# A decoder step on one core: TensorE's expert loop goes over rounds, up projections in 448-column products, VectorE set by set

## The chip, the cores and the metric

The program runs on one core of one Trainium2 chip. The metric is device time in microseconds (us) of one execution. The kernel before was timed in three executions and once more under the profiler. TensorE (PE) multiplies matrices into PSUM, VectorE (DVE) and ScalarE (ACT) work element by element, SyncE (SP) issues the weight loads, GpSimd (POOL) issues other transfers. Engines run side by side and wait for each other only at semaphores.

## The reference, cut to what matters

One inference step of a two-layer decoder, for a prompt of 256 tokens and 8 sample tokens together (264 tokens of 1024 numbers, all float32). The last sub-layer of the second layer is a mixture of eight SwiGLU experts, of which each token takes two:

```python
def swiglu(h, w1, w3, w2):
    return (jax.nn.silu(h @ w1) * (h @ w3)) @ w2

def moe(h, rw, rb, w1, w3, w2):
    ...
    top_v, top_i = lax.top_k(logits, TOP_K)
    gates = jax.nn.softmax(top_v, axis=-1)
    combine = jnp.sum(jax.nn.one_hot(top_i, N_EXPERTS, dtype=F32) * gates[..., None], axis=1)
    for e in range(N_EXPERTS):
        out = out + combine[:, e:e + 1] * swiglu(t, w1[e], w3[e], w2[e]).astype(F32)
```

For one expert `w1` and `w3` (the two up projections, "gate" and "up" here) are 1024 by 1792 and `w2` (the down projection) is 1792 by 1024, so an expert has 22.02 MB of weights and eight have 176.2 MB. A final norm follows.

## The kernel before

Everything ahead of the experts (the trunk) is written out straight and is the same in both kernels. Then the tokens are sorted to the experts. A round gives each expert 96 rows (`CAP`), in three sets of 32 (`SETS`). The kernel can make up to three rounds. With these inputs it makes one: eight expert passes.

TensorE's stationary operand is a set's 32 tokens by 128 inputs, which fills 32 of its 128 columns. So four products over four different ranges of weight columns go one beside the other (`c` or `d` from 0 to 3), each into its own 32 partitions of PSUM. I call four such products that start together a group. A float32 product has two records in the trace.

TensorE loops over pairs of experts (L1403, `pair`), two written out in the body, so the loop is gone through four times. An expert is six calls. `up_block(g, b)` (L1416) makes the gate (`g` 0) or up (`g` 1) projection of block `b` of `BLOCKS`: block 0 has 1024 hidden columns, in products of 256 columns, block 1 has 768, in products of 192. The order is gate block 0, up block 0, gate block 1, up block 1. Sets 0 and 1 share a PSUM bank, and set 2 of gate and up share another. `down_part` (L1435) makes the down projection in products of 256 columns, over the hidden columns of block 0 and then of block 1. It waits for `hid_ready`.

VectorE (L2354 and on) waits for the end of `up_block(1, b)`, multiplies SiLU(gate) by up for two sets (L2362) and for the third (L2364), transposes the block into `ehid` (L2367) and raises `hid_ready`. Block 0's part of that runs while TensorE is in block 1, block 1's while TensorE is in `down_part(0)`. Then it transposes the next expert's tokens (L2369). ScalarE makes the SiLU (L1697, L1699), copies the outputs (L1702), and issues the rows' transfers (L1682, L1706).

SyncE loads the weights (L577 to L620): 24 loads an expert (`CHUNKS`) into 16 slots (`MOE_RING`) that are used in turn. A load may start when TensorE has left the slot's last content (`expert_left`). The first 16 loads are issued in the trunk. An up load brings two inputs a partition times 1024 or 768 columns, which is two pieces of 4096 or 3072 bytes a partition. A down load brings 1024 or 512 KB.

Of the kernel before, what the change touches and what calls it, by code (L numbers as in the profile page):

```python
# [9 lines left out]
ALU = mybir.AluOpType  # L10
ACT = mybir.ActivationFunctionType
AX = mybir.AxisListType.X

P = 128
DM = 1024
# [13 lines left out]
SETS = 3  # L29
ML, XH = 256, 4  # L30
BLOCKS = ((0, 1024), (1024, 768))
DOWN = ((0, 2), (2, 2), (4, 2), (6, 2), (8, 2), (10, 2), (12, 1), (13, 1))
ET0 = BLOCKS[0][1] // P
# [219 lines left out]
def trunk_kernel(nc, w, consts, outs):  # L253
# [8 lines left out]
    with ctx:  # L262
# [7 lines left out]
        def sb(name, shape, dt=F32):  # L270
            return ctx.enter_context(nc.sbuf_tensor(name, shape, dt))
# [175 lines left out]
        tok = (R.take(SETS, BLOCKS[0][1] // 4), R.take(SETS, BLOCKS[1][1] // 4))  # L447
# [32 lines left out]
        rounds = sb("rounds", [P, 2], mybir.dt.int32)  # L480
# [60 lines left out]
        def _(sp):  # L541
# [34 lines left out]
            downs = [w["moe_w2"][0][:, f0:f0 + fn, :].rearrange("e (p t) n -> p e t n", p=P) for f0, fn in BLOCKS]  # L576

            def expert_load(e, j, s):

                pick = slice(e, e + 1) if isinstance(e, int) else bass.ds(e, 1)  # L580
                if j < 16:
                    (f0, n), q = BLOCKS[j // 8], j % 4
                    src, k = ups[j % 8 // 4][:, pick, 2 * q:2 * q + 2, f0:f0 + n], 2
                else:
                    f0, k = DOWN[j - 16]
                    b = int(f0 >= ET0)
                    src, n = downs[b][:, pick, f0 - b * ET0:f0 - b * ET0 + k, :], DM
                sp.dma_start(moe_view(s, k, n), src.rearrange("p e t n -> p (e t) n")).then_inc(moe_full[s], 16)

            def expert_left(p, i):  # L590

                h, j = i // CHUNKS, i % CHUNKS
                if j == CHUNKS - 1:
                    sp.wait_ge(sem("down_full"), p * 2 + (h + 1))
                elif j < 16 and j % 4 == 3:
                    sp.wait_ge(sem("gate_full" if j % 8 == 3 else "up_full"), p * 4 + (2 * h + j // 8 + 1))
                else:
                    before = sum(jj >= 16 or jj % 4 < 3 for jj in range(j + 1))
                    sp.wait_ge(chunk_done, p * 38 + (19 * h + before))
# [232 lines left out]
        def _(pe):  # L832
# [569 lines left out]
            pairs = pe.value_load(rounds[0:1, 0:1], min_val=NE // 2, max_val=3 * NE // 2)  # L1402
            with nc.Fori(0, pairs, engines=[mybir.EngineType.PE], hint_back_edge=True) as pair:  # L1403
                for h in range(2):
                    n = pair * 2 + h

                    def arrive(j):

                        i = h * CHUNKS + j
                        s = i % MOE_RING  # L1410
                        pe.wait_ge(moe_full[s], pair * 48 + (base_full[s] + 16 * (i // MOE_RING + 1)))

                    def weights(j, k, width):
                        return moe_view((h * CHUNKS + j) % MOE_RING, k, width)

                    def up_block(g, b):  # L1416

                        f0, fn = BLOCKS[b]
                        j0 = 8 * b + 4 * g
                        narrow = fn // 4  # L1420
                        for q in range(4):
                            arrive(j0 + q)
                            wv = weights(j0 + q, 2, fn)
                            for k in range(2):
                                for t in range(SETS):
                                    to, at = (3 * b + g, t * narrow) if t < 2 else (3 * b + 2, g * 256)
                                    for c in range(4):
                                        ins = mm(psum[32 * c:32 * c + 32, to, at:at + narrow], hg[:, h, 2 * q + k, 32 * t:32 * t + 32],  # L1428
                                                 wv[:, k, c * narrow:(c + 1) * narrow], start=(q == 0 and k == 0 and t != 1),
                                                 stop=(q == 3 and k == 1), skip_group_check=True)  # L1430
                            if q < 3:
                                ins.then_inc(chunk_done, 1)
                        ins.then_inc(sem("gate_full" if g == 0 else "up_full"), 1)

                    def down_part(part):  # L1435

                        j0 = 16 + 4 * part
                        pe.wait_ge(sem("hid_ready"), n * 2 + (part + 2))
                        for q, (f0, fn) in enumerate(DOWN[4 * part:4 * part + 4]):
                            arrive(j0 + q)  # L1440
                            wv = weights(j0 + q, fn, DM)
                            for f in range(fn):
                                for t in range(SETS):
                                    to, at = (6, t * 256) if t < 2 else (7, 0)
                                    for d in range(4):
                                        ins = mm(psum[32 * d:32 * d + 32, to, at:at + 256], ehid[:, f0 + f, 32 * t:32 * t + 32],  # L1446
                                                 wv[:, f, d * 256:(d + 1) * 256], start=(f0 + f == 0 and t != 1),
                                                 stop=(f0 + f == ET - 1), skip_group_check=True)
                            ins.then_inc(sem("down_full") if part and q == 3 else chunk_done, 1)

                    pe.wait_ge(sem("hg_ready"), n + 1)
                    up_block(0, 0)
                    up_block(1, 0)
                    up_block(0, 1)
                    up_block(1, 1)
                    pe.wait_ge(sem("ys_low"), n + 1)
                    pe.wait_ge(sem("ys_high"), n + 1)
                    down_part(0)
                    down_part(1)


        @block.scalar
        def _(act):
# [226 lines left out]
            with act.Fori(0, pairs) as pair:  # L1690
                for h in range(2):
                    n = pair * 2 + h
                    act.wait_ge(sem("hg_ready"), n + 1)
                    rows_load(n + 1)
                    for b, (f0, fn) in enumerate(BLOCKS):
                        act.wait_ge(sem("gate_full"), n * 2 + (b + 1))
                        af(tok[b][:, 0:2, :].rearrange("p t f -> p (t f)"), psum[:, 3 * b, 0:fn // 2], ACT.Silu).then_inc(sem("silu_tok"), 1)  # L1697
                        act.wait_ge(sem("up_full"), n * 2 + (b + 1))
                        af(tok[b][:, 2, :], psum[:, 3 * b + 2, 0:fn // 4], ACT.Silu).then_inc(sem("silu_tok"), 1)  # L1699
                    act.wait_ge(sem("down_full"), n + 1)  # L1700
                    act.wait_ge(sem(f"ys_out{h}"), pair * 64 + 1)
                    af(ys[:, h, 0:512], psum[:, 6, :], ACT.Copy).then_inc(sem("ys_low"), 1)  # L1702
                    act.wait_ge(sem("ys_low"), n + 2)
                    act.wait_ge(sem("ys_high"), n + 2)
                    for d in range(4):
                        act.dma_start(xg_slots[:, bass.ds(n, 1), :, d * 256:(d + 1) * 256].rearrange("s n j c -> s (n j) c"),  # L1706
                                      ys[32 * d:32 * d + 32, h, :].rearrange("s (j c) -> s j c", j=SETS)).then_inc(sem(f"ys_out{h}"), 16)
# [13 lines left out]
        def _(dve):  # L1721
# [610 lines left out]
            step(v.tensor_scalar(cnts[:, 2:3], cnts[:, 3:4], 1.0, -1.0, ALU.mult, ALU.add))  # L2332
            v.tensor_copy(rounds[:, 0:1], cnts[:, 3:4])
# [20 lines left out]
            with dve.Fori(0, pairs) as pair:  # L2354
                for h in range(2):
                    n = pair * 2 + h
                    for b, (f0, fn) in enumerate(BLOCKS):
                        t0, tn = f0 // P, fn // P
                        dve.wait_ge(sem("up_full"), n * 2 + (b + 1))
                        dve.wait_ge(sem("silu_tok"), n * 4 + (2 * b + 1))  # L2360
                        ab = tok[b][:, 0:2, :].rearrange("p j f -> p (j f)")
                        v.tensor_tensor(ab, ab, psum[:, 3 * b + 1, 0:fn // 2], ALU.mult)  # L2362
                        dve.wait_ge(sem("silu_tok"), n * 4 + (2 * b + 2))
                        v.tensor_tensor(tok[b][:, 2, :], tok[b][:, 2, :], psum[:, 3 * b + 2, 256:256 + fn // 4], ALU.mult)\  # L2364
                            .then_inc(sem("hid_tok"), 1)
                        dve.wait_ge(sem("hid_tok"), n * 2 + (b + 1))
                        v.transpose(by_set(ehid[:, t0:t0 + tn, :]), turned(tok[b], tn)).then_inc(sem("hid_ready"), 1)  # L2367
# [63 lines left out]
```

## Time and profile before

| | us |
|---|---|
| median of three runs | 1473.3 |
| lowest and highest | 1468.97, 1475.33 |
| the profiled execution | 1477.06 |
| its span, first to last instruction | 1475.3 |
| trunk, up to the first expert product | 992.1 |
| eight experts | 457.2 |
| what follows them | 26.0 |

The profile is of one execution. Engine names with an ending (PEld is TensorE's weight load, SPq and ACTq the queues' own instructions) are explained at the groups of rows. "issue" as the releaser of a wait means that the engine waited for nothing that the profile shows. Ends of products are modelled, so a product's record lasts past the time at which the next can start.

### The profile page before, as it was taken

What the parts mean: (1) busy time and instruction counts of PE and PEld (TensorE: products, weight loads), DVE (VectorE), ACT (ScalarE), POOL (GpSimd) and SP (SyncE); (2) the same over time, 40 slices, a digit from 0 to 9 for tenths busy, and PEclk for the clock granted to TensorE, in tenths of its full rate; (3) what the DMA queues carried; (4) which work ended last, traced back from release to release, by engine and by line L of the source; (5) the groups of instructions that cost most, each with busy time, mean ns of one, the idle gap of its engine ahead of it and who ended that gap; (6) DMA issues with size and microseconds to landing.
All of it is one profiled execution on the core that took longest, in us unless ns stands there. A gap on an engine that the chain in (4) does not pass through costs nothing. (4 is left out here: it accounts for less than half of the span.)

```text
span 1475.3 us, 30830 instructions
## 1 busy us (share of the span) xinstructions
PE 1408.7 (95%) x13666; PEld 1090.3 (74%) x13666; DVE 488.2 (33%) x1268; ACT 198.5 (13%) x417; POOL 126.3 (9%) x156
## 2 busy tenths in 40 slices
PE   7999999999999999999999999989999999999992
PEld 5888677788887888888888786666676676675672
DVE  4255676520262211412179527130010110110113
ACT  2121122101211100000111312130000000000001
POOL 3003424300010200000000101010000000000001
PEclk9999999899999999999999998989999999999996
DMA  9743654764484896434444645769999999999962
GB/s 273 240 145 103 181 145 140 243 210 159 140 317 140 290 402 201 142 129 157 157 151 142 204 150 202 298 265 346 392 408 387 401 405 392 397 403 387 403 241 100
DMA packets 182010, 368.42 MB, mean 250 GB/s; under 512 B 9251, under 2 KB 123195, under 8 KB 175584
## 3 DMA queue, kind: packets, MB, share of 16 engines
q1 hardware_dynamic: 155448, 288.93, 54.2%
q0 software_dynamic: 19264, 71.23, 14.1%
q10 hardware_dynamic: 7168, 6.30, 1.4%
q8 instruction: 110, 1.80, 0.5%
q14 instruction: 20, 0.16, 0.0%
HBM read 338.74 MB, written 28.49 MB: 249 GB/s over the span
## 5 line engine op out<-in xcount | busy, mean ns | idle before, releaser
L870 PE MATMUL psum<-hT,ring 128*128 128x264 f32 (+1 forms) x1008 | 230.2, 390 | 1.7 <-ACT hT L1479 1.1
L870 PE MATMUL psum<-arena,ring 128*128 128x264 f32 x992 | 226.9, 392 | 1.5 <-ACT arena L1646 0.8
L870 PEld LDWEIGHTS psum<-hT,ring 128*128 128x128 f32 (+1 forms) x1008 | 191.3, 191 | 38.3 <-issue 3.0
L870 PEld LDWEIGHTS psum<-arena,ring 128*128 128x128 f32 x992 | 191.1, 193 | 35.8 <-issue 1.2
L1428 PE MATMUL psum<-ring,arena 128*32 128x256 f32 (+1 forms) x4224 | 206.3, 353 | 5.2 <-issue 5.2
L1428 PEld LDWEIGHTS psum<-ring,arena 128*32 128x32 f32 x4224 | 142.2, 110 | 67.4 <-issue 9.0
L1295 PE MATMUL psum<-hT,ring 128*128 128x264 f32 x704 | 157.1, 386 | 0.0
L1295 PEld LDWEIGHTS psum<-hT,ring 128*128 128x128 f32 x704 | 133.7, 190 | 22.8
L1191 PE MATMUL psum<-ring,arena 128*128 128x256 f32 x512 | 115.6, 387 | 0.0
L1191 PEld LDWEIGHTS psum<-ring,arena 128*128 128x128 f32 x512 | 98.7, 194 | 19.0 <-issue 5.3
L1767 DVE TENSOR_TENSOR arena<-psum,rstd 128x264 f32<-128x264 f32 (+3 forms) x113 | 42.0, 391 | 194.0 <-PE psum L1295 111.0
L2362 DVE TENSOR_TENSOR arena<-arena,psum 128x512 f32<-128x512 f32 (+1 forms) x16 | 9.9, 620 | 286.9 <-PE psum L1428 286.9
L1428 PE MATMUL psum<-arena 128*32 128x256 f32 (+1 forms) x1920 | 95.7, 361 | 7.9 <-issue 6.6
L1446 PE MATMUL psum<-ring,arena 128*32 128x256 f32 x1728 | 96.9, 379 | 0.4 <-issue 0.3
L1428 PEld LDWEIGHTS psum<-arena 128*32 128x32 f32 x1920 | 64.6, 112 | 38.6 <-issue 13.2
L1446 PEld LDWEIGHTS psum<-ring,arena 128*32 128x32 f32 x1728 | 71.8, 110 | 23.2 <-issue 1.8
L1773 DVE TENSOR_TENSOR xT<-xT,psum 128x264 f32<-128x264 f32 x40 | 17.1, 429 | 136.1 <-PE psum L870 136.0
L1446 PE MATMUL psum<-arena 128*32 128x256 f32 x960 | 52.6, 379 | 0.0
L2179 DVE SCALAR_TENSOR_TENSOR arena<-arena,par 128x256 f32<-128x256 f32 x120 | 48.2, 480 | 0.2
L1479 ACT ACTIVATE hT<-xT,par 128x264 f32<-128x264 f32 x48 | 23.9, 512 | 175.6 <-DVE xT L1773 175.6
L1446 PEld LDWEIGHTS psum<-arena 128*32 128x32 f32 x960 | 32.0, 110 | 19.4 <-issue 0.7
L826 POOL DMA_INDIRECT arena<-expert_rows,rowi x6 | 5.6, 934 | 464.3 <-ACTq L1710 462.8
(418 smaller groups left out, 1113.5 us busy)
## 6 DMA issues: line engine op xcount, KB each, us to landing
ring<-in_moe_w_dram SPq DMA_DIRECT2D x72, 1024.0 KB, 14.4
arena<-in_moe_w_dram SPq DMA_DIRECT2D x40, 1024.0 KB, 13.8
ring<-in_moe_w_dram SPq DMA_DIRECT2D x44, 768.0 KB, 14.3
ring<-in_ffn_w_dram SPq DMA_DIRECT2D x30, 1024.0 KB, 5.4
ring<-in_w_in_even_dram SPq DMA_DIRECT2D x22, 1024.0 KB, 6.2
arena<-in_moe_w_dram SPq DMA_DIRECT2D x20, 768.0 KB, 13.4
ring<-in_cache_mem_k_dram POOLq DMA_DIRECT2D x12, 1024.0 KB, 10.5
ring<-in_cache_mem_v_dram POOLq DMA_DIRECT2D x12, 1024.0 KB, 5.7
```

What stands on the lines that cost most here:

```text
L826: pool.indirect_dma_start(back[j][0:n, c, :], None, xg[:, :], bass.IndirectOffsetOnAxis(ap=rowi[0:n, c, j:j + 1], axis=0))\
L870: ins = mm(outs_[m][0:mw, 0:T], wv[:, k, m * mw:(m + 1) * mw], rhs(base + k), start=(base + k == 0), stop=(kc == len(chunks) - 1 and k == ...
L1191: ins = mm(o[:, 0:256], mT[:, k, m * P:(m + 1) * P], wv[:, k, :], start=(k == 0), stop=(k == KT - 1))
L1295: ins = mm(o[:, 0:T], wv[:, k, m * P:(m + 1) * P], hT[:, k, :], start=(k == 0), stop=(k == KT - 1))
L1428: ins = mm(psum[32 * c:32 * c + 32, to, at:at + narrow], hg[:, h, 2 * q + k, 32 * t:32 * t + 32], wv[:, k, c * narrow:(c + 1) * narrow], s ...
L1446: ins = mm(psum[32 * d:32 * d + 32, to, at:at + 256], ehid[:, f0 + f, 32 * t:32 * t + 32], wv[:, f, d * 256:(d + 1) * 256], start=(f0 + f ...
L1479: af(hT[:, t, :], xT[:, t, :], ACT.Copy, scale=gain(par_name, t0 + t)).then_inc(sem("h_ready"), 1)
L1767: return v.tensor_tensor(dst, src, rstd[0:src.shape[0], a:b], ALU.mult)
L1773: free((name, t), v.tensor_tensor(xT[:, t, :], xT[:, t, :], bank((name, t))[:, 0:T], ALU.add), wait=True)
L2179: v.scalar_tensor_tensor(out=mixo[:, OT + t, 0:NP], in0=gp[:, t, k:k + NP], scalar=gain("ccw", 4 * k + t), in1=mixo[:, OT + t, 0:NP], op0= ...
L2362: v.tensor_tensor(ab, ab, psum[:, 3 * b + 1, 0:fn // 2], ALU.mult)
```

## The change

TensorE's loop goes over rounds, and its body has all eight experts written out, so with one round it is gone through once. The other engines keep their loops over pairs. An up projection is no longer cut in two blocks: each of the eight 128-row slices of the inputs is one load of 896 KB (one piece of 7168 bytes a partition), and products have 448 columns. Each set has a PSUM bank of its own: gate in banks 0 to 2, up in 3 to 5. The order is gate over all slices, up over all slices, down. ScalarE makes the SiLU of an expert in one instruction. VectorE multiplies and transposes set by set, and raises `hid_ready` once a set. `up_set` raises `up_full` once a set, in the last slice. The down projection takes the first four hidden slices (`HEAD`) set by set, each behind that set's `hid_ready`, and the other ten slice by slice as before.

```diff
-BLOCKS = ((0, 1024), (1024, 768))
+FQ = FE // 4
+HEAD = 4
...
-        tok = (R.take(SETS, BLOCKS[0][1] // 4), R.take(SETS, BLOCKS[1][1] // 4))
+        tok = R.take(SETS, FQ)
...
                 if j < 16:
-                    (f0, n), q = BLOCKS[j // 8], j % 4
-                    src, k = ups[j % 8 // 4][:, pick, 2 * q:2 * q + 2, f0:f0 + n], 2
+                    src, k, n = ups[j // 8][:, pick, j % 8:j % 8 + 1, :], 1, FE
...
-            pairs = pe.value_load(rounds[0:1, 0:1], min_val=NE // 2, max_val=3 * NE // 2)
-            with nc.Fori(0, pairs, engines=[mybir.EngineType.PE], hint_back_edge=True) as pair:
-                for h in range(2):
-                    n = pair * 2 + h
+            turns = pe.value_load(rounds[0:1, 2:3], min_val=1, max_val=3)
+            with nc.Fori(0, turns, engines=[mybir.EngineType.PE], hint_back_edge=True) as turn:
+                for e in range(NE):
...
+                    def up_set(k, t, wv, to):
+
+                        for c in range(4):
+                            ins = mm(psum[32 * c:32 * c + 32, to, 0:FQ], hg[:, e % 2, k, 32 * t:32 * t + 32], wv[:, 0, c * FQ:(c + 1) * FQ],
+                                     start=(k == 0), stop=(k == KT - 1), skip_group_check=True)
+                        return ins
...
+                    pe.wait_ge(sem("hg_ready"), turn * NE + (e + 1))
+                    for k in range(KT):
+                        arrive(k)
+                        for t in range(SETS):
+                            ins = up_set(k, t, weights(k, 1, FE), t)
+                        ins.then_inc(sem("gate_full") if k == KT - 1 else chunk_done, 1)
+                    for k in range(KT):
+                        arrive(8 + k)
+                        for t in range(SETS):
+                            ins = up_set(k, t, weights(8 + k, 1, FE), 3 + t)
+                            if k == KT - 1:
+                                ins.then_inc(sem("up_full"), 1)
+                        if k < KT - 1:
+                            ins.then_inc(chunk_done, 1)
...
+                    arrive(16)
+                    arrive(17)
+                    for t in range(SETS):
+                        pe.wait_ge(sem("hid_ready"), turn * (NE * SETS) + (SETS * e + t + 2))
+                        for f in range(HEAD):
+                            ins = down_set(f, t, weights(16 + f // 2, 2, DM)[:, f % 2, :])
+                            if t == SETS - 1 and f % 2:
                                 ins.then_inc(chunk_done, 1)
...
-                    for b, (f0, fn) in enumerate(BLOCKS):
-                        act.wait_ge(sem("gate_full"), n * 2 + (b + 1))
-                        af(tok[b][:, 0:2, :].rearrange("p t f -> p (t f)"), psum[:, 3 * b, 0:fn // 2], ACT.Silu).then_inc(sem("silu_tok"), 1)
-                        act.wait_ge(sem("up_full"), n * 2 + (b + 1))
-                        af(tok[b][:, 2, :], psum[:, 3 * b + 2, 0:fn // 4], ACT.Silu).then_inc(sem("silu_tok"), 1)
+                    act.wait_ge(sem("gate_full"), n + 1)
+                    af(tok[:, :, :], psum[:, 0:SETS, 0:FQ], ACT.Silu).then_inc(sem("silu_tok"), 1)
...
+            v.tensor_scalar(rounds[:, 2:3], cnts[:, 3:4], 2.0 / NE, None, ALU.mult)
...
-                        v.transpose(by_set(ehid[:, t0:t0 + tn, :]), turned(tok[b], tn)).then_inc(sem("hid_ready"), 1)
+                    dve.wait_ge(sem("silu_tok"), n + 1)
+                    for t in range(SETS):
+                        dve.wait_ge(sem("up_full"), n * SETS + (t + 1))
+                        v.tensor_tensor(tok[:, t, :], tok[:, t, :], psum[:, 3 + t, 0:FQ], ALU.mult).then_inc(sem("hid_tok"), 1)
+                        dve.wait_ge(sem("hid_tok"), n * SETS + (t + 1))
+                        v.transpose(by_set(ehid[:, :, 32 * t:32 * t + 32]), turned(tok[:, t:t + 1, :], ET)).then_inc(sem("hid_ready"), 1)
```

## Rows read from the trace of the kernel before

**Rows 1.** Stretches: length, busy time by engine, granted clock, DMA share, GB/s.

```profile
1108.50:1222.40 113.90, 110.44 (x2208) 77.23 (x2209) 13.22 (x16) 6.09 (x11) 0.00 (x0) 1.00 1.02 398
...
992.10:1449.30 457.20, 444.85 (x8832) 309.69 (x8832) 52.51 (x64) 23.81 (x44) 0.00 (x0) 0.99 0.95 369
1449.30:1475.30 26.00, 0.00 (x0) 0.00 (x0) 12.10 (x13) 6.44 (x12) 5.60 (x6) 0.56 0.42 140
```

**Rows 2.** TensorE's waits in the experts: us in total, times, longest.

```profile
PE psum L1428 <- issue: 11.9, 12, 2.4
```

**Rows 3.** The chain that ended last, second pair: start, length, what.

```profile
1106.09 2.42 issue
1108.51 36.52 PE psum L1428 x764
1145.02 0.89 issue
...
1146.43 18.13 PE psum L1446 x336
...
1197.30 0.39 issue
...
1220.26 2.14 issue
...
1334.50 2.06 issue
```

**Rows 4.** TensorE's timeline in three stretches: start, length, records.

```profile
1185.10 9.94 PE L1428 MATMUL psum<-arena 128*32 128x192 f32 x240
...
1336.57 8.78 PE L1428 MATMUL psum<-arena 128*32 128x256 f32 x128 [2.06 <-issue]
...
146.15 1.08 PE L1050 MATMUL psum<-arena 128*128 128x512 f32 x2
```

**Rows 5.** Experts by line and shape: busy us, mean ns of one | idle before.

```profile
L1428 PE MATMUL psum<-arena 128*32 128x192 f32 x960 | 39.8, 326 | 0.0
...
L2367 DVE STREAM_TRANSPOSE arena<-arena 128x768 f32<-128x768 f32 x8 | 13.0, 1619 | 0.3
...
L2367 DVE STREAM_TRANSPOSE arena<-arena 128x576 f32<-128x576 f32 x8 | 9.9, 1238 | 0.3
L2362 DVE TENSOR_TENSOR arena<-arena,psum 128x512 f32<-128x512 f32 x8 | 5.5, 687 | 174.1 <-PE psum L1428 174.1
L2362 DVE TENSOR_TENSOR arena<-arena,psum 128x384 f32<-128x384 f32 x8 | 4.4, 554 | 112.7 <-PE psum L1428 112.7
```

**Rows 6.** Timeline where one engine hands to the other (two stretches).

```profile
1145.91 0.52 PE L1428 MATMUL psum<-ring,arena 128*32 128x192 f32 x4 [0.89 <-issue]
...
1146.57 0.55 DVE L2362 TENSOR_TENSOR arena<-arena,psum 128x384 f32<-128x384 f32 x1 [14.30 <-PE psum L1428]
1147.04 0.34 DVE L2364 TENSOR_TENSOR arena<-arena,psum 128x192 f32<-128x192 f32 x1
1147.42 1.25 DVE L2367 STREAM_TRANSPOSE arena<-arena 128x576 f32<-128x576 f32 x1
...
991.51 0.41 DVE L2351 STREAM_TRANSPOSE arena<-psum 128x256 f32<-128x256 f32 x1
...
992.06 4.12 PE L1428 MATMUL psum<-arena 128*32 128x256 f32 x44 [1.26 <-DVE arena L2351]
```

**Rows 7.** DMA: queues in the experts, two stretches, last load (landing us).

```profile
q8 instruction: 72, 1.18, 1.0%
...
1271.40:1288.80 17.40, 17.40 (x329) 10.90 (x324) 0.42 (x1) 0.60 (x1) 0.00 (x0) 1.00 1.02 391
...
1308.70:1329.20 20.50, 19.80 (x400) 14.76 (x396) 3.52 (x4) 0.33 (x1) 0.00 (x0) 1.00 1.02 411
...
ring<-in_moe_w_dram SPq DMA_DIRECT2D x1, 512.0 KB, 14.3
...
1406.85 8.10 SPq L588 DMA_DIRECT2D ring<-in_moe_w_dram  x4
```

More of the change, by code:

```diff
@@ L30 @@
 ML, XH = 256, 4
-BLOCKS = ((0, 1024), (1024, 768))
+FQ = FE // 4
 DOWN = ((0, 2), (2, 2), (4, 2), (6, 2), (8, 2), (10, 2), (12, 1), (13, 1))
-ET0 = BLOCKS[0][1] // P
+HEAD = 4
 CHUNKS = 24
@@ L479, in trunk_kernel @@
         rowi = sb("rowi", [P, 3, 2], U32)
-        rounds = sb("rounds", [P, 2], mybir.dt.int32)
+        rounds = sb("rounds", [P, 3], mybir.dt.int32)
         a_log_t, dt_bias_t, D_row, ea_t = small[0:SH, 0:1], small[0:SH, 1:2], small[0:1, 2:2 + SH], small[0:SH, 20:21]
@@ L575, in _ @@
             ups = [w[n][0].rearrange("e (p t) n -> p e t n", p=P) for n in ("moe_w1", "moe_w3")]
-            downs = [w["moe_w2"][0][:, f0:f0 + fn, :].rearrange("e (p t) n -> p e t n", p=P) for f0, fn in BLOCKS]
+            down = w["moe_w2"][0].rearrange("e (p t) n -> p e t n", p=P)
             def expert_load(e, j, s):
@@ L581, in expert_load @@
                 if j < 16:
-                    (f0, n), q = BLOCKS[j // 8], j % 4
-                    src, k = ups[j % 8 // 4][:, pick, 2 * q:2 * q + 2, f0:f0 + n], 2
+                    src, k, n = ups[j // 8][:, pick, j % 8:j % 8 + 1, :], 1, FE
                 else:
                     f0, k = DOWN[j - 16]
-                    b = int(f0 >= ET0)
-                    src, n = downs[b][:, pick, f0 - b * ET0:f0 - b * ET0 + k, :], DM
+                    src, n = down[:, pick, f0:f0 + k, :], DM
                 sp.dma_start(moe_view(s, k, n), src.rearrange("p e t n -> p (e t) n")).then_inc(moe_full[s], 16)
@@ L594, in expert_left @@
                     sp.wait_ge(sem("down_full"), p * 2 + (h + 1))
-                elif j < 16 and j % 4 == 3:
-                    sp.wait_ge(sem("gate_full" if j % 8 == 3 else "up_full"), p * 4 + (2 * h + j // 8 + 1))
-                else:
-                    before = sum(jj >= 16 or jj % 4 < 3 for jj in range(j + 1))
-                    sp.wait_ge(chunk_done, p * 38 + (19 * h + before))
+                elif j == 7:
+                    sp.wait_ge(sem("gate_full"), p * 2 + (h + 1))
+                elif j == 15:
+                    sp.wait_ge(sem("up_full"), p * (2 * SETS) + SETS * (h + 1))
+                else:
+                    sp.wait_ge(chunk_done, p * 42 + (21 * h + j + 1 - j // 8))
             sp.wait_ge(sem("aos_done"), 2)
@@ L1407, in arrive @@
                     def arrive(j):
-                        i = h * CHUNKS + j
-                        s = i % MOE_RING
-                        pe.wait_ge(moe_full[s], pair * 48 + (base_full[s] + 16 * (i // MOE_RING + 1)))
+                        i = e * CHUNKS + j
+                        pe.wait_ge(moe_full[i % MOE_RING], turn * (16 * CHUNKS // 2) + (base_full[i % MOE_RING] + 16 * (i // MOE_RING + 1)))
                     def weights(j, k, width):
-                        return moe_view((h * CHUNKS + j) % MOE_RING, k, width)
@@ L1416, in up_block @@
[L1416 to L1431, printed above, removed]
-                                ins.then_inc(chunk_done, 1)
-                        ins.then_inc(sem("gate_full" if g == 0 else "up_full"), 1)
@@ L1435, in down_part @@
[L1435 to L1441, printed above, removed]
+                        return moe_view((e * CHUNKS + j) % MOE_RING, k, width)
+                    def up_set(k, t, wv, to):
[3 more added lines that the diff above has]
+                        return ins
@@ new lines, in down_set @@
+                    def down_set(f, t, wf):
+                        to, at = (6, t * 256) if t < 2 else (7, 0)
+                        for d in range(4):
+                            ins = mm(psum[32 * d:32 * d + 32, to, at:at + 256], ehid[:, f, 32 * t:32 * t + 32], wf[:, d * 256:(d + 1) * 256],
+                                     start=(f == 0 and t != 1), stop=(f == ET - 1), skip_group_check=True)
+                        return ins
+                    pe.wait_ge(sem("hg_ready"), turn * NE + (e + 1))
@@ new lines, in _ @@
+                    pe.wait_ge(sem("ys_low"), turn * NE + (e + 1))
+                    pe.wait_ge(sem("ys_high"), turn * NE + (e + 1))
+                    arrive(16)
[5 more added lines that the diff above has]
+                            if t == SETS - 1 and f % 2:
+                                ins.then_inc(chunk_done, 1)
@@ L1442, in down_part @@
+                    for q, (f0, fn) in enumerate(DOWN):
+                        if f0 >= HEAD:
+                            arrive(16 + q)
                             for f in range(fn):
                                 for t in range(SETS):
[L1444 to L1459, printed above, removed]
+                                    ins = down_set(f0 + f, t, weights(16 + q, fn, DM)[:, f, :])
@@ L1462, in _ @@
+                            ins.then_inc(sem("down_full") if f0 + fn == ET else chunk_done, 1)
         @block.scalar
@@ L2356, in _ @@
                     n = pair * 2 + h
[L2357 to L2366, printed above, removed]
-                        v.transpose(by_set(ehid[:, t0:t0 + tn, :]), turned(tok[b], tn)).then_inc(sem("hid_ready"), 1)
+                    dve.wait_ge(sem("silu_tok"), n + 1)
[4 more added lines that the diff above has]
+                        v.transpose(by_set(ehid[:, :, 32 * t:32 * t + 32]), turned(tok[:, t:t + 1, :], ET)).then_inc(sem("hid_ready"), 1)
                     dve.wait_ge(sem("rows_in"), n * 64 + 64)
```

## The prediction

> **What bounds the kernel now.** I read the stretches first. The experts take 457.2 of the 1475.3 us of the span, and TensorE is busy in 444.85 of them, with the granted clock at 0.99 of its upper level, 2.4 GHz [rows 1]. Nothing outside the experts changes but one short VectorE instruction (under 0.34 us, the price of 192 columns [rows 6], if nothing hides it), so the trunk's 992.1 us and the 26.0 us behind the experts stay [rows 1]. In the same stretch the DMA engines are busy too: a share of 1.02 and 398 GB/s in the second pair [rows 1]. So two resources are full, and the reader should see which one has slack.
>
> TensorE's waits tell that. No wait for a load stands among them. What there is goes to "issue": 11.9 us in 12 places [rows 2]. The chain shows where: 2.42, 2.14 and 2.06 us between two turns of the pair loop, and some 0.4 to 0.9 us inside the body, near the ends of the 192-column blocks [rows 3]. So TensorE sets the time, and its losses are in the supply of instructions.
>
> The loads still have slack, and it can be counted. The last one is issued by 1406.85 + 8.10 = 1415.0 us and lands 14.3 us later, at 1429.3 [rows 7]. It is used for the last 24 records. The down projection takes 18.13 us for 336 records, which are 84 groups of four, so 0.2158 us a group [rows 3]. Six groups are 1.3 us, so the use is at 1449.3 - 1.3 = 1448.0 us, 18.7 us behind the landing.
>
> **TensorE's products, before and after.** A 256-column group takes 0.2158 us. For 192 columns, 240 records (60 groups) take 9.94 us [rows 4], of which the last record's modelled 0.326 us [rows 5] comes off: 9.61 / 59 = 0.163 us. So 64 columns cost 0.053 us, and 448 columns cost 0.2158 + 3 x 0.053 = 0.375 us on that line, 0.378 if time goes with the columns through zero. I take 0.376. An expert's up projections are now 96 groups of each width, 96 x (0.2158 + 0.163) = 36.4 us. After: 2 projections x 8 slices x 3 sets x 2 passes are 96 groups of 448, 36.1 us. The same columns are streamed, and only the small fixed part of a group is halved: 0.3 us an expert. The down projection keeps its 84 groups, 18.1 us. No row shows 448 columns. The widest product is 512, in another layout: two records in 1.08 us that follow a weight load [rows 4], which with 0.16 us for the modelled tail off are 0.46 us each, at most 0.40 us for 448. That is the upper bound, 2.5 us an expert dearer, and 0.375 the lower. I take the line, since its two points are in this very layout.
>
> **What goes away.** Eight experts of products are 8 x (36.4 + 18.1) = 436 us, so 457.2 holds 21 us of losses:
> - The turns of the loop. Three of them idle TensorE 2.42 + 2.14 + 2.06 = 6.6 us [rows 3]. With one round the new loop isn't taken back at all, so they go. They were behind nothing: what TensorE waits for at a turn ("hg_ready", the loads) was there already, so no other wait appears in their place.
> - The gaps inside the body, 11.9 - 6.6 = 5.3 us [rows 2]. The experts fetch 72 instruction packets [rows 7], one per 6.35 us. For 17,664 records (products and weight loads [rows 1]) that is about 245 records a packet, or 30.7 groups. A packet lasts 30.7 x 0.2158 = 6.6 us in 256-column blocks but 5.0 us in 192-column blocks, which is faster than they come on average, and the gaps stand at the ends of those blocks. At 448 columns a packet lasts 11.5 us, and the records fall from 17,664 to 11,520. So I take these gaps as gone.
> - A wait's full price is more than its idle time, since the last product's modelled end lies 0.326 - 0.163 = 0.16 us past the time at which the next could start: 12 x 0.16 = 1.9 us, gone with the waits.
> - The clock. After the third turn 128 records (32 groups) take 8.78 us [rows 4] where 7.1 are normal, so 1.7 us go to a granted clock of 1.2 GHz behind a 2.06 us pause. That one goes. The same happens at the experts' start, about 1.7 us, and stays.
> - That leaves 21 - 6.6 - 5.3 - 1.9 - 3.4 = 3.8 us that I can't assign. I keep half.
>
> The Trainium skill ("Runtime: NRT & Kernel Launch", "Instruction fetch mechanics") says that instructions are fetched ahead in sequence, that a taken branch out of the window forces a fetch, and that crossing a block is mostly hidden. By the turns' 2.1 to 2.4 us the trace agrees with the branch. By the last part the gaps inside the body would have another cause, and the sum without them would be 7 us smaller (a rival below).
>
> **What is added.** Before, a block's hidden values were turned long before the down projection asked for them. Now up_full for set 0 comes two sets ahead of the end, and the down projection stands behind set 0's hid_ready. I count from T, the start of set 0's last group. TensorE is through at T + 5 x 0.376 = 1.88. VectorE starts 0.14 us after a modelled end (0.52 us from 1145.91, then 1146.57 [rows 6]), and that end is 0.376 + 0.16 after T: 0.68. The multiply costs 0.62 us for 448 columns (between 0.554 for 384 and 0.687 for 512 [rows 5]), the handover 0.04 (1147.38 to 1147.42 [rows 6]), the transpose 0.98 (0.381 us less for 192 columns less, so 1.238 - 0.254 [rows 5]). The end is T + 2.32. TensorE restarts 0.14 us behind a transpose (991.92 to 992.06 [rows 6]), at T + 2.46. So it waits 0.58 us, with the whole down projection queued behind it. Set 0's head is 8 groups, 1.73 us, to 4.19. Set 1 is ready at 2.32 + 1.64 + 0.14 = 4.10, set 2 at 5.74 against 5.92. Both are covered, by 0.1 to 0.2 us. Bounds: 0.4 us if VectorE overlaps its instructions as it does at 1147.04, 1.4 us if its chain is 20% longer, as the cover of sets 1 and 2 is then gone too (0.9 + 0.24 + 0.24). I take 0.6 an expert, 4.8 us. ScalarE's single SiLU has the whole up projection, 18 us, to hide in. VectorE's next-expert transpose stands behind three sets instead of a block, with most of the down projection ahead of its use.
>
> **The loads.** Bytes and number stay, the order changes, and pieces are 7168 bytes instead of 4096 and 3072. The queue moved 411 GB/s in a stretch of mostly 4096-byte pieces and 391 in one of mostly 3072-byte pieces with the rows' transfers among them [rows 7]. I take no change. The head keeps two loads' slots until set 2, up to 3.5 us longer, which a queue 14.3 us deep doesn't feel. As the queue is full, landings hardly move when TensorE gets faster, so its gain comes off the 18.7 us of slack. With a gain of 15 some 4 us are left: still covered, barely.
>
> **The sum.** 8 x (36.1 + 18.1) = 433.8, plus 4.8 for the new wait, 1.7 for the clock, 1.9 kept: 442.2 against 457.2, a gain of 15. Against its own 1477.06 the profiled execution would take 1462. The median of the runs is 3.8 us below it, so 1458.3. I add 0.7 for the thin cover of the loads: 1459.
>
> **Rivals.**
> - The loads decide the end. Two thirds of the bytes are up loads, some 290 us of queue time, so each 1% that 7168-byte pieces are slower costs 2.9 us, the first 4 us hidden. At 4% the time is 1459 + 7.5 = 1466.5. For it speaks the full queue, against it that longer pieces were not slower. About 1464; 0.12.
> - The gaps inside the body stay, having another cause than the supply: 5.3 + 1.9 = 7 us, 1466. Against it speaks that they stand at the narrow blocks' ends. 0.10. The last part of the Trainium skill's rule above ("Runtime: NRT & Kernel Launch", "Instruction fetch mechanics") would have it so.
> - VectorE's chain is 20% longer: 8 x 0.8 = 6 us, 1465. 0.10.
> - Slower than before: a 448-column group doesn't follow the line. Each 0.01 us more a group costs 96 x 8 x 0.01 = 7.7 us. From 0.396 us on nothing is gained. From 0.405 on it is slower by over 0.5%. Nearest row is the 512-column pair, 0.40 after scaling. If column-wise streams of four wide operands lose 10%, 0.414, the time is 1459 + 29 = 1488; at the scaled 0.40 it is 1479, within 0.5%. Against it: 192 and 256 lie on one line. 0.07, with slower loads (9% and more) included.
> - More than forecast: the wait is at its lower bound and the unassigned losses all go: 1459 - 1.6 - 1.9 - 1.7 (a drop of the clock less in the median runs) = 1454. 0.08.
>
> **How the numbers follow.** The forecast has 0.53. The measurement can tell a change of about 0.5% from none, so 1466 is where "faster" begins. Forecast and the better case are below it, 0.61, with two thirds of the first and half or more of the next two rivals, 0.20: faster 0.81, within 0.5% 0.12, slower 0.07. The range goes from 1452, the better case less the runs' spread, to 1467, which takes in most of the first three rivals.
>
> **What would show it.** 3072 records of 448 columns at 0.376 us a group; no waits for "issue" in the experts; about 47 instruction packets; eight waits of about 0.6 us on VectorE's transposes at the down projection's start and none for sets 1 and 2; the experts at 442 us; and no wait for a load. A wait of TensorE's for a load in the last experts would be the first rival, a longer group spacing the fourth.

## The result, and the profile after

The median fell to 1452.5 us (four executions, 1451.7 to 1457.1). The kernel before, run beside it once more, had 1471.1 (four executions, 1468.4 to 1475.3). The ratio is 0.9867, with a 95% interval of 0.984 to 0.9893: faster by 1.3%. The forecast was 1459, which is 6.5 us too slow. The losses went and the new wait came as put, but three terms of the sum had the wrong size, and the loads ran faster than assumed.

The stretches of the changed kernel show where the time went. The columns are those of [rows 1], the stretches are trunk, experts, what follows, 8 us of a down projection in which up loads are on their way, and the first products of the experts.

```profile
0.00:984.30 984.30, 955.68 (x4834) 773.96 (x4834) 422.14 (x1193) 168.21 (x362) 120.16 (x150) 0.98 0.59 199
984.30:1423.20 438.90, 437.05 (x5760) 185.84 (x5760) 50.73 (x63) 19.65 (x19) 0.00 (x0) 1.00 0.96 383
1423.20:1449.70 26.50, 0.00 (x0) 0.00 (x0) 12.16 (x13) 6.50 (x12) 5.61 (x6) 0.59 0.42 138
...
1192.00:1200.00 8.00, 8.00 (x156) 4.82 (x152) 0.00 (x0) 0.00 (x0) 0.00 (x0) 1.00 1.02 421
...
984.34:987.40 3.06, 3.06 (x20) 0.88 (x24) 0.00 (x0) 0.48 (x1) 0.00 (x0) 0.50 0.28 83
```

The experts went from 457.2 us [rows 1] to 438.9, 18.3 less. TensorE idles 1.85 us in them instead of 12.35. The trunk is 7.8 us shorter in this execution than in the one profiled before, and that isn't the change's: its code is the same but for the one short VectorE instruction, its mean granted clock was 0.98 here and 0.97 there, and over all executions that were profiled it took between 982.9 and 992.1 us. So I compare experts with experts.

The waits of TensorE in the experts (total us, times, longest), against [rows 2]:

```profile
PE psum L1424 <- DVE arena L2360: 1.8, 8, 0.2
PE psum L1416 <- DVE arena L2349: 1.3, 1, 1.3
```

No wait for "issue" is left, and none for a load has come. Eight short waits for VectorE's transpose are new. The second row is the start of the experts, which was there before [rows 6]. The chain that ended last (start, length, what) has, in place of the turns in [rows 3], the hand-over to VectorE and back:

```profile
984.34 36.34 PE psum L1416 x368
1020.71 0.63 DVE arena L2358
1021.36 0.96 DVE arena L2360
1022.37 18.34 PE psum L1424 x336
1040.71 34.62 PE psum L1416 x368
1075.35 0.63 DVE arena L2358
1076.01 0.96 DVE arena L2360
1077.01 18.34 PE psum L1424 x336
1095.35 34.62 PE psum L1416 x368
```

The first up projection takes 1.72 us more than the next for the same 368 records: that is the clock at the start (granted clock 0.50 up to 987.40), which the prediction left standing at 1.7. From 1040.71 to 1095.35 an expert takes 54.64 us. The timeline of one such place (start, length, engine, records):

```profile
1075.35 0.62 DVE L2358 TENSOR_TENSOR arena<-arena,psum 128x448 f32<-128x448 f32 x1 [34.06 <-PE psum L1416]
1076.01 0.95 DVE L2360 STREAM_TRANSPOSE arena<-arena 128x448 f32<-128x448 f32 x1
1076.88 0.58 DVE L2358 TENSOR_TENSOR arena<-arena,psum 128x448 f32<-128x448 f32 x1
1077.01 6.25 PE L1424 MATMUL psum<-ring,arena 128*32 128x256 f32 x112 [0.22 <-DVE arena L2360]
1077.49 0.95 DVE L2360 STREAM_TRANSPOSE arena<-arena 128x448 f32<-128x448 f32 x1
...
1078.98 0.95 DVE L2360 STREAM_TRANSPOSE arena<-arena 128x448 f32<-128x448 f32 x1
```

VectorE starts 0.02 us behind the modelled end of set 0 (1040.71 + 34.62 = 1075.33), and TensorE 0.05 us behind the transpose (1076.96). The prediction had 0.14 us for each. The down projection's 112 records then run without a gap, so sets 1 and 2 are covered, as put. Their transposes end at 1078.44 and 1079.93, and TensorE comes to them 1.73 and 3.45 us after 1077.01: 0.3 and 0.5 us of cover, where the prediction counted 0.1 to 0.2.

The loads. The instruction queue brought 46 packets, 72 before [rows 7]; the last load took 22.9 us to land:

```profile
q8 instruction: 46, 0.75, 0.7%
...
ring<-in_moe_w_dram SPq DMA_DIRECT2D x1, 512.0 KB, 22.9
```

SyncE's timeline has the issue of that load:

```profile
1386.64 1.65 SPq L586 DMA_DIRECT2D ring<-in_moe_w_dram  x1
```

A landing time counts from the start of the issue, so this load lands at 1386.64 + 22.9 = 1409.5. It is used at 1423.2 - 1.3 = 1421.9: 12.4 us of slack. The prediction added the landing time to the end of the issues; counted from the start of the last one, 1414.6, the 18.7 us before are 19.1. The expectations below put the slack of the changed kernel at 13.

### The profile page after: what moved, and what is told of

It is laid out like the page before. It is cut to its first block and busy times, and to the rows that moved or that the text cites. A ratio compares the mean times of both kernels' runs of the same rounds, so it can differ in the third digit from the quotient of the medians.

```text
span 1449.7 us, 24604 instructions
## 1 busy us (share of the span) xinstructions
PE 1392.7 (96%) x10594; PEld 959.8 (66%) x10594; DVE 485.0 (33%) x1269; ACT 194.4 (13%) x393; POOL 125.8 (9%) x156
## 3 DMA queue, kind: packets, MB, share of 16 engines
q10 hardware_dynamic: 7168, 6.30, 1.4%
## 5 line engine op out<-in xcount | busy, mean ns | idle before, releaser
L869 PE MATMUL psum<-arena,ring 128*128 128x264 f32 x992 | 224.0, 389 | 1.5 <-ACT arena L1646 0.8
L1416 PE MATMUL psum<-ring,arena 128*32 128x448 f32 x2112 | 200.6, 539 | 0.0
L1416 PEld LDWEIGHTS psum<-ring,arena 128*32 128x32 f32 x2112 | 68.1, 110 | 129.1 <-issue 128.4
L2358 DVE TENSOR_TENSOR arena<-arena,psum 128x448 f32<-128x448 f32 x24 | 14.2, 593 | 275.2 <-PE psum L1416 275.2
L1416 PE MATMUL psum<-arena 128*32 128x448 f32 x960 | 93.2, 546 | 1.3 <-DVE arena L2349 1.3
L1424 PEld LDWEIGHTS psum<-ring,arena 128*32 128x32 f32 x1728 | 55.7, 110 | 40.5 <-DVE arena L2360 4.1
L1416 PEld LDWEIGHTS psum<-arena 128*32 128x32 f32 x960 | 31.2, 111 | 60.7 <-issue 60.2
L1424 PEld LDWEIGHTS psum<-arena 128*32 128x32 f32 x960 | 30.8, 110 | 24.0 <-DVE arena L2360 4.1
```

What stands on the lines that cost most here:

```text
L869: ins = mm(outs_[m][0:mw, 0:T], wv[:, k, m * mw:(m + 1) * mw], rhs(base + k), start=(base + k == 0), stop=(kc == len(chunks) - 1 and k == ...
L1416: ins = mm(psum[32 * c:32 * c + 32, to, 0:FQ], hg[:, e % 2, k, 32 * t:32 * t + 32], wv[:, 0, c * FQ:(c + 1) * FQ], start=(k == 0), stop=(k ...
L2358: v.tensor_tensor(tok[:, t, :], tok[:, t, :], psum[:, 3 + t, 0:FQ], ALU.mult).then_inc(sem("hid_tok"), 1)
```

## The experiments

A group is four products side by side, as before. Where an experiment was timed, the ratio is to the kernel before on the same chip, and the experts' length is that of the profiled execution.

**One part alone.** `pair_448` is the changed kernel with TensorE's loop over pairs put back:

```diff
-            with nc.Fori(0, turns, engines=[mybir.EngineType.PE], hint_back_edge=True) as turn:
-                for e in range(NE):
+            with nc.Fori(0, pairs, engines=[mybir.EngineType.PE], hint_back_edge=True) as pair:
+                for e in range(2):
```

> The changed kernel with the pair loop put back: 448-column products, set by set, but two experts in the body. By the supply account the turns cost again what they cost before, 3 x 2.2 us and some 0.2 us of restart each, and nothing else: experts about 446 us, three waits for issue, none inside the body, time about 1460. By the rival the gaps inside the body come back with the loop: experts 451 us or more, time about 1465.

Measured: 1460.7 us (1454.8 to 1466.9), ratio 0.9923 [0.9893, 0.9952], experts 443.8. Its waits, and three places of its chain:

```profile
PE psum L1416 <- issue: 5.8, 3, 2.0
PE psum L1424 <- DVE arena L2360: 1.8, 8, 0.2
```

```profile
1092.37 1.88 issue
...
1203.73 1.91 issue
...
1315.12 1.99 issue
```

All "issue" waits stand at the three turns, none in the body. So with 448 columns the gaps in the body are gone whatever the loop does, and the turns come back with the loop. This run has the new loads and their order as well; `cols112` below keeps those and cuts the products, and there the waits inside the body are back.

`loop_only` is the other half: the kernel before, its blocks of 256 and 192 columns and its loads, with TensorE's loop over rounds.

```diff
-            with nc.Fori(0, pairs, engines=[mybir.EngineType.PE], hint_back_edge=True) as pair:
-                for h in range(2):
-                    n = pair * 2 + h
+            with nc.Fori(0, turns, engines=[mybir.EngineType.PE], hint_back_edge=True) as turn:
+                for e in range(NE):
+                    h = e % 2
+                    n = turn * NE + e
```

> The kernel before with the new loop alone: eight experts written out, products of 256 and 192 columns as before. If the gaps inside the body come from the supply of instructions running short in the 192-column blocks, they stay, and only the turns go: 6.6 us of waits, 0.5 us of restarts, and 1.7 us where the clock had dropped. Experts about 449 us, waits for issue about 5 us in some nine places, time about 1463. The rival, that the gaps hang on the loop's turn (the body starting anew at each turn), has them gone too: experts about 441 us, no waits for issue, time about 1455.

Measured: 1461.5 us (1453.9 to 1466.4), ratio 0.9915 [0.9884, 0.9947], experts 443.2, between the two theories. Its waits and one place of the chain:

```profile
PE psum L1429 <- issue: 2.3, 5, 0.8
PE psum L1447 <- issue: 0.9, 3, 0.3
```

```profile
1186.63 5.41 PE psum L1429 x128
1192.04 0.84 issue
1192.88 0.52 PE psum L1429 x5
```

The gaps in the body stay without the turns, eight of them, but smaller: 3.2 us. Before, they were 5.6, as one wait at the down projection's line adds to the 5.3 of [rows 2]:

```profile
PE psum L1446 <- issue: 0.3, 1, 0.3
```

Without the clock drops at a start or a turn, before, loop alone, all but the loop and both have 453.8, 443.2, 443.8 and 437.2 us. The parts bring 10.6 and 10.0 alone and 16.6 together. They overlap by 4 us, because each also shrinks the other's loss: in `loop_only` the gaps idle TensorE 2.4 us less, in `pair_448` the turns 0.8 us less, and a wait costs more than its idle time (below).

**The new wait.** `two_slices` takes the last two slices of the up projection set by set, so set 0 is done eight groups of 448 ahead of the end instead of four:

```diff
+                    for t in range(SETS):
+                        ins = up_set(KT - 2, t, weights(8 + KT - 2, 1, FE), 3 + t)
+                        if t == SETS - 1:
                             ins.then_inc(chunk_done, 1)
+                        up_set(KT - 1, t, weights(8 + KT - 1, 1, FE), 3 + t).then_inc(sem("up_full"), 1)
```

> The changed kernel with the last two slices of the up projection done set by set instead of the last one, so that set 0 ends 3.0 us ahead of the down projection instead of 1.5. If the eight waits on VectorE's first transpose are a cost by themselves, each 0.38 us goes: experts 438.9 - 3.0 = 435.9 us, time about 1449.5, no wait of TensorE on VectorE. The rival: the wait only moves on to set 1 or to the loads, whose slack shrinks from 13 us to 10, and the time stays at 1452.

Measured: 1450.9 us (1448.5 to 1454.0), ratio 0.9849 [0.9824, 0.9874], experts 435.4. The one wait that is left, and the chain:

```profile
PE psum L1416 <- DVE arena L2353: 1.3, 1, 1.3
```

```profile
1040.32 36.08 PE psum L1416 x384
1076.40 18.13 PE psum L1424 x336
1094.53 36.08 PE psum L1416 x384
```

From the first product of the experts to the last the chain is TensorE's products and nothing else: 36.08 / 96 = 0.3758 us a group of 448, 54.21 us an expert. Against that, the changed kernel's 54.64 hold 0.43 us for the wait, 3.4 us in eight experts, and 3.5 are gone here.

`head2` shrinks the head instead, so that sets 1 and 2 have half the cover:

```diff
-HEAD = 4
+HEAD = 2
```

> The changed kernel with a head of two hidden slices instead of four. VectorE needs 1.5 us from set to set, a head of four covers 1.73 us of it and a head of two 0.86 us. If the cover of sets 1 and 2 is that thin, both become waits of 0.64 us: 8 x 1.28 = 10 us, experts about 449 us, time about 1463. If the cover was not thin, nothing changes, 1452.

Measured: 1462.6 us (1455.4 to 1466.2), ratio 0.9918 [0.9886, 0.9951], experts 447.3. Its waits:

```profile
PE psum L1424 <- DVE arena L2359: 8.4, 24, 0.4
```

All 24 sets now wait. A head of two gives VectorE 0.86 us less for each set, which is more than the cover of 0.3 and 0.5 us at a head of four. The experts are 8.4 us longer, and 10.1 if the changed kernel's 1.7 us for the clock at its start, which this execution doesn't have, are taken off: the 10 us that were expected.

**What the gaps are.** `cols112` cuts each product of 448 columns in four of 112, with the same columns, loads and order:

```diff
-                        for c in range(4):
-                            ins = mm(psum[32 * c:32 * c + 32, to, 0:FQ], ...
+                        for b in range(4):
+                            for c in range(4):
+                                ins = mm(psum[32 * c:32 * c + 32, to, 112 * b:112 * b + 112], ...
```

> The changed kernel with each 448-column product cut into four of 112 columns in the same bank, so an expert has 1536 + 336 product records and as many weight loads, 15 instruction packets of 250. It measures the supply by itself. In the kernel before, packets never came closer than 5.9 us, also where TensorE used one up in 5.0 us. If 6 us is the supply's floor, an expert takes 15 x 6.0 = 90 us, less a packet or two kept ahead: experts about 700 us, time about 1715. If the supply is not the limit, 112 columns cost 0.096 us a group, 36.9 us for the up projections: experts about 444 us, time about 1457.

`cols112_light` is the same with nearly empty queues: from the second expert on, a load brings 128 columns only, so most of the later experts' weights are left out.

```diff
+                if not isinstance(e, int) or e:
+                    dst, src = dst[:, :, 0:128], src[:, :, 0:128]
```

> The same, and from the second expert on a weight load brings only the first 128 columns of each row, so that the DMA engines have little to do (the weights used are then mostly those of the first expert). If the supply is slow because the instruction packets share full queues, packets come closer than 6 us and the experts take less time than in the run with full loads. If the supply has its own pace, the spacing stays at 6.0 us and the experts at the same time.

One execution each: 1615.8 and 1519.7 us. The waits and the experts' stretch, of `cols112` and then of `cols112_light`:

```profile
PE psum L1417 <- issue: 117.3, 81, 4.1
...
987.40:1586.60 599.20, 479.96 (x14976) 409.27 (x14976) 51.03 (x63) 19.64 (x19) 0.00 (x0) 0.96 0.80 283
```

```profile
PE psum L1420 <- issue: 45.9, 84, 1.9
...
985.50:1491.40 505.90, 459.33 (x14976) 388.97 (x14976) 50.87 (x64) 19.65 (x20) 0.34 (x1) 1.00 0.16 45
```

Products short enough make instructions the bound, and both kernels fetch the same 118 packets. But the pace isn't fixed, as the first theory had it: the experts take 599 us, between its 700 and the 444 of the other. From the start of one packet to the next the trace of `cols112` has 3.8 us (median of 8 intervals) where the DMA share is under 0.2, 4.2 us (64 intervals) where it is between 0.2 and 0.9, and 5.8 us (45) where it is over 0.9. That of `cols112_light` has 3.85 us (95) under 0.2. A packet that is on its way takes no longer with full loads (median 0.96 us, against 1.13). So packets start late behind full queues; what in the queues holds them isn't shown. The kernel before has the same: its two shortest intervals, 3.75 and 4.16 us, come last, from 1424.4 on, as the loads run out. The expectation's "never came closer than 5.9 us" leaves them out.

**Is that all of the loss?** Both kernels with the narrow products, before and `loop_only`, with the same light loads:

> The kernel before, pair loop and all, with the same light loads. The gaps inside the body vanish. If a turn of the loop is the fetch of the first packet behind the branch, it gets shorter with light queues but stays: 3 waits of 1 to 2 us, experts 440 to 442 us. If the turns hang on the full queues alone, they vanish too, 436 us; if not at all, they stay at 2.1 to 2.4 us.

> The kernel before with the new loop alone (products of 256 and 192 columns), and from the second expert on a weight load brings only the first 128 columns of each row (later experts mostly use the first one's weights). If the gaps at packet boundaries in the 192-column blocks come from a supply that the full queues slow down, they vanish here: packets can come every 3.8 us and 5.0 us are needed. Experts 8 x 54.5 = 436 us (1.7 more with a clock drop at their start), no wait for issue. If the gaps have another cause, some 3 us of waits for issue in about eight places stay, experts 443 us.

One execution each: 1449.9 and 1448.7 us. First the chain of `before_light`, over its first turn, and its one wait and its experts' stretch:

```profile
984.36 38.06 PE psum L1431 x768
1022.42 18.13 PE psum L1449 x336
1040.55 36.32 PE psum L1431 x768
1076.87 18.13 PE psum L1449 x336
1095.00 36.32 PE psum L1431 x768
```

```profile
PE psum L1431 <- DVE arena L2354: 1.3, 1, 1.3
...
984.40:1421.80 437.40, 437.30 (x8832) 269.09 (x8832) 52.59 (x64) 23.76 (x44) 0.00 (x0) 1.00 0.24 67
```

The turn at 1095.00 costs nothing, where one of the theories had 1 to 2 us, and the experts behind the first take the products' 36.32 + 18.13 = 54.45 us each. The first has 1.74 us more for the clock at the start. The experts of `loop_only_light`:

```profile
984.70:1420.60 435.90, 435.80 (x8832) 297.96 (x8832) 52.53 (x64) 23.77 (x44) 0.00 (x0) 1.00 0.24 67
```

`loop_only_light` had no clock drop at its start, and its experts are 1.5 us shorter for it. Light loads alone are worth 457.2 - 437.4 = 19.8 us to the kernel before, with its pair loop and narrow products untouched: turns, gaps in the body, the clock after the third turn and the 3.8 us that nothing was assigned to. That full loads slow the products themselves isn't the reason: `two_slices` has full loads, and past the clock at its start it stands at its products' time.

**The loads.** `pieces3584` brings two inputs times 896 columns a load, pieces of 3584 bytes instead of 7168:

```diff
-                    src, k, n = ups[j // 8][:, pick, j % 8:j % 8 + 1, :], 1, FE
+                    q, f0 = j % 8 // 2, j % 2 * (FE // 2)
+                    src, k, n = ups[j // 8][:, pick, 2 * q:2 * q + 2, f0:f0 + FE // 2], 2, FE // 2
```

> The changed kernel with up loads of two inputs by 896 columns: the same 896 KB a load, but pieces of 3584 bytes instead of 7168. If the longer pieces are why the loads kept 13 us of slack instead of the 4 that were forecast, the queue falls from about 418 GB/s in stretches without the rows' transfers to about 405, and the last load's slack falls to 4 to 8 us, at an unchanged time of about 1452. If the piece length is nothing, the slack stays at 13 us.

One execution: 1455.7 us, experts 437.4. Its last load, from SyncE's timeline the issue, and 8 us at the same place of a down projection as 1192.00:1200.00 above:

```profile
ring<-in_moe_w_dram SPq DMA_DIRECT2D x1, 512.0 KB, 23.0
```

```profile
1396.03 1.93 SPq L587 DMA_DIRECT2D ring<-in_moe_w_dram  x1
```

```profile
1196.00:1204.00 8.00, 8.00 (x156) 4.83 (x152) 0.00 (x0) 0.00 (x0) 0.00 (x0) 1.00 1.03 415
```

Landed at 1419.0, used at 1426.0: 7.0 us of slack instead of 12.4. Of the 5.4 us, 1.5 are that the experts were shorter by that much, without a clock drop at their start; counted from that start, the last load lands 3.9 us later (429.1 against 425.2). The queue is a little slower, 415 against 421 GB/s in the rows shown and 412 against 417 over all stretches of 2 us without a rows' transfer. The time doesn't move, as the loads don't set it. The edit also frees slots two at a time, so the 3.9 us are not shown to be the pieces' alone.

**The two best beside each other.** The changed kernel and `two_slices` again, on one chip and against the same executions of the kernel before:

> The changed kernel once more, to stand beside the next run on one chip: experts 437 to 439 us (1.7 us with or without a clock drop at their start), time 1452 to 1455.

> The version with the last two slices set by set, once more beside the changed kernel: 3.4 us less in the experts, a ratio to the kernel before lower by 0.0023. If that 3.4 us is given back elsewhere, the two medians agree within 1 us.

Measured: 1455.1 us (1452.9 to 1455.6), ratio 0.9885 [0.9864, 0.9905], and 1449.7 us (1445.0 to 1454.3), ratio 0.9851 [0.9822, 0.9879]. Experts 439.0 and 435.5. The intervals overlap, so the whole time alone doesn't prove the second the better. The experts, 3.5 us apart both times, and the wait that is gone speak for it. `two_slices` is the best version found.

## Why the prediction missed by 6.5 us, step by step

**Products.** 0.376 us a group of 448 columns was forecast from the line through 192 and 256; 0.3758 was measured, in 3072 records. The rival of a group off the line is out.

**The turns and the gaps in the body.** Both went, and no other wait took their place. `pair_448` has the turns without the gaps, and `loop_only` gaps without the turns. The reason given, that a packet is used up faster than the next comes, is borne out by `cols112`. What I had not seen is why packets come so late: 5.8 us behind full queues and 3.8 beside nearly idle ones. A packet lasts 5.0 us in a 192-column block, 6.6 in a 256-column block and 11.5 at 448 columns. Only the first is shorter than 5.8, and none is shorter than 3.8, which fits that the gaps stood in the narrow blocks and just behind them and that `before_light` has none.

The Trainium skill ("Runtime: NRT & Kernel Launch", "Instruction fetch mechanics") says that crossing from one block of instructions to the next is mostly hidden and that a taken branch out of the window forces a fetch. With light loads these runs agree with the first and show no stall at the branch either (0 us at 1095.00); with full queues both cost, 5.6 and 6.6 us of idle time in the kernel before. So what costs is how long the fetch takes beside the loads, and the measurement decides. The rival that drew on the first, that the gaps in the body would stay, is out.

**The step that failed** is "That leaves 21 - 6.6 - 5.3 - 1.9 - 3.4 = 3.8 us that I can't assign. I keep half." The 3.8 us belong to the same late packets, since `before_light` loses nothing but the clock at its start. All of it went, not half: 1.9 us too much in the sum.

The trace of before shows where it lay, if one counts not idle time but from the start of one group to the start of the next, against the steady 0.163 and 0.2158 us. The experts then lose 20.8 us: 7.9 at the three turns (6.6 idle), 8.0 at the ten waits inside the body (5.6 idle), 1.7 at eight places in or just behind the 192-column blocks where TensorE's products show no wait, and 3.2 by the clock. So a wait cost 0.2 to 0.4 us more than its idle time, not the 0.16 that the prediction took off, and some stalls stayed hidden behind modelled ends. One of them is seen at the weight loads, which stood still for 0.52 us; its price is 0.42 us. The second row is the clock behind the third turn:

```profile
1203.67 0.37 PEld L1446 LDWEIGHTS psum<-ring,arena 128*32 128x32 f32 x11 [0.52 <-issue]
...
1336.57:1339.80 3.23, 3.23 (x32) 1.62 (x36) 0.00 (x0) 0.23 (x1) 0.00 (x0) 0.50 1.05 399
```

**The new wait** was sized at 0.58 us ("0.6 an expert, 4.8 us") and is 0.43, 3.4 us in all, near the lower bound of 0.4: the hand-overs take 0.02 and 0.05 us, not 0.14 each. I took 0.14 from one place where VectorE followed another shape and one where TensorE started on another product. Set 0 ends 0.60 us behind the start of its last group (1074.73), not 0.54, which takes 0.06 of that back. 1.4 us too much. The rival of a longer VectorE chain is out.

These two make the 3.3 us by which the experts are shorter than forecast (442.2 against 438.9).

**The loads.** "I take no change" in their speed was wrong, and so was "some 4 us are left: still covered, barely". With a gain of 18.3 us, 19.1 - 18.3 = 0.8 us should have been left; 12.4 are. Counted from the start of the experts, the last load landed at 436.8 us before, at 434.3 in `loop_only`, which has the same loads and experts 14 us shorter, at 425.2 in the changed kernel and at 429.1 in `pieces3584`. So "landings hardly move when TensorE gets faster" nearly held (2.5 us). About 4 us are what `pieces3584` takes back, and the other 5 may be the order of the loads, their sizes or the fewer instruction packets; no run tested those apart. The 0.7 us added "for the thin cover of the loads" had nothing behind it, and the rival of the loads points the other way.

**The total.** 3.3 + 0.7 = 4.0 of the 6.5 us are of the change. 2.2 are that the kernel before had a median of 1471.1 with one more execution, not 1473.3, and 0.3 stay open. The case that came is the prediction's fifth, "more than forecast", at 1454 with 0.08: it put the wait at its lower bound and let all unassigned losses go. Its third term, the clock, is what didn't come: the drop at the experts' start was there in the profiled execution, with 1.72 us.

## What to carry to other kernels

Where TensorE waits for "issue" beside full DMA queues, divide the records by the instruction packets and compare the time that a packet lasts with the packets' spacing in that very stretch; here wider products, which make a packet last longer, and a body without turns each took part of the loss away, and both together all of it; lighter loads did so alone. Idle time is not the whole price of a stall: time that a sum of waits can't assign may be found by counting from start to start of the products against their steady pace. A wait that an edit moves onto the path is best taken away by handing over one step earlier: here one more slice set by set was worth 3.5 us.

## What the runs showed of the hardware that was not expected

- Instruction packets of 16 KB for TensorE start 3.8 us apart where the DMA share is under 0.2 and 5.8 us apart where it is over 0.9, in `cols112`, where TensorE uses them up faster than that.
- A turn of TensorE's loop, 2.1 to 2.4 us with the weights' loads running [rows 3] and 1.9 to 2.0 in `pair_448`, costs nothing measurable in `before_light`.
- With 7168 bytes a piece in the up loads the queue ran at 417 GB/s where no rows were moved (421 in the stretch shown), with 3584 bytes in `pieces3584` at 412 (415).
- A group of four side-by-side float32 products takes 0.163, 0.2158 and 0.3758 us at 192, 256 and 448 columns: one line, with a fixed part of some 4 ns.
